# Mixture of experts: 24 block slots in place of 32, with the emptier half of the experts two to a block

**Profile.** One profiled execution on the slowest core, in us unless ns is written; L12 is line 12 of the kernel. 1 busy time (PEld: TensorE's weight loads), 2 busy tenths in 40 slices (PEclk: granted clock), 3 DMA queues, 4 the chain that ended last, 5 costly groups with the idle time before them and its releaser, 6 DMA issues.

```text
span 2719.6 us, 29892 instructions
## 1 busy us (share of the span) xinstructions
PE 2491.4 (92%) x10224; PEld 1400.3 (51%) x10240; DVE 1235.6 (45%) x2700; ACT 921.8 (34%) x1890; POOL 191.2 (7%) x371
## 2 busy tenths in 40 slices
PE   6999899789999999999589998997899999999994
PEld 3475344555665544454346743455566554444542
DVE  3434478866642411111333427788666323111115
ACT  2231379654541111111222215785555211111113
POOL 0000041000000000000200001310000000000002
PEclk9999999899999999999799999998999998999996
DMA  6100101401000399999511001113010005999975
GB/s 240 44 32 26 35 13 53 117 2 47 1 11 39 124 376 363 364 367 368 198 35 59 1 26 38 39 37 105 1 47 1 26 31 217 378 364 366 367 284 209
DMA packets 105712, 370.54 MB, mean 136 GB/s; under 512 B 20758, under 2 KB 40172, under 8 KB 81004
## 3 DMA queue, kind: packets, MB, share of 16 engines
q1 hardware_dynamic: 91760, 318.54, 32.4%
q0 software_dynamic: 13824, 50.34, 4.8%
HBM read 304.42 MB, written 64.30 MB: 136 GB/s over the span
## 4 chain that ended last, share of the span: by engine, by line
PE 71%; DVE 12%; issue 8%; ACT 6%; POOL 1%; PEldq 1%; DMA 1%; PEld 1%; DVEq 0%; ACTq 0%; SPq 0%; POOLq 0%
PE bank L1203 16%; PE bank L771 10%; PE bank L1220 8%; PE bank L1121 8%; PE bank L851 6%; PE bank L760 5%; PE bank L774 5%; PE bank L883 4%; ACT group_arena L1479 3%; DVE group_arena L1944 2%; DVE residual L2300 1%; PE bank L1189 1%; PE bank L1138 1%; PE bank L1195 1%; DVE group_arena L1719 1%
## 5 line engine op out<-in xcount | busy, mean ns | idle before, releaser
L771 PE MATMUL bank<-w_ring,normed_cols 128*128 128x260 f32 (+4 forms) x1280 | 436.8, 493 | 10.5 <-ACT heads_cols L1504 8.7
L771 PEld LDWEIGHTS bank<-w_ring,normed_cols 128*128 128x128 f32 x1280 | 239.1, 193 | 181.0 <-issue 154.1
L774 PE MATMUL bank<-normed_cols,w_ring 128*128 128x512 f32 x640 | 282.8, 601 | 7.3 <-ACT group_arena L1381 6.4
L760 PE MATMUL bank<-ident,group_arena 128*128 128x128 f32 (+1 forms) x1200 | 182.7, 295 | 113.9 <-DVE group_arena L1719 90.7
L1220 PE MATMUL bank<-heads_cols,group_arena 128*128 128x512 f32 x512 | 231.8, 595 | 2.8 <-DVE group_arena L2260 2.8
L1203 PE MATMUL bank<-w_ring,group_arena 128*128 128x512 f32 x512 | 225.2, 593 | 3.5 <-ACT group_arena L1618 3.5
L760 PEld LDWEIGHTS bank<-ident,group_arena 128*128 128x128 f32 (+1 forms) x1200 | 146.4, 150 | 158.2 <-issue 79.5
L1121 PE MATMUL bank<-w_ring,heads_cols 128*128 128x512 f32 x512 | 225.5, 595 | 2.0 <-DVEq L255 2.0
L1203 PE MATMUL bank<-normed_cols,group_arena 128*128 128x512 f32 x512 | 224.9, 592 | 0.0
L2260 DVE COPY group_arena<-bank 128x256 f32<-128x256 f32 x64 | 27.1, 424 | 395.4 <-PE bank L1210 395.4
L774 PEld LDWEIGHTS bank<-normed_cols,w_ring 128*128 128x128 f32 x640 | 122.3, 193 | 160.3 <-issue 152.1
(11 more groups left out here) (325 smaller groups left out, 3188.1 us busy)
## 6 DMA issues: line engine op xcount, KB each, us to landing
heads_cols<-in_expert_w_down SPq DMA_DIRECT2D x64, 1024.0 KB, 8.9
w_ring<-in_expert_w_gate SPq DMA_DIRECT2D x32, 1024.0 KB, 10.1
w_ring<-in_expert_w_up SPq DMA_DIRECT2D x32, 1024.0 KB, 15.0
normed_cols<-in_expert_w_gate SPq DMA_DIRECT2D x32, 1024.0 KB, 10.3
normed_cols<-in_expert_w_up SPq DMA_DIRECT2D x32, 1024.0 KB, 14.4
expert_rows<-group_arena SPq DMA_DIRECT2D x64, 512.0 KB, 9.1
w_ring<-in_w_in SPq DMA_DIRECT2D x6, 2048.0 KB, 9.1
expert_rows<-heads_cols SPq DMA_DIRECT2D x1, 8192.0 KB, 27.7
```

Of the source, the lines that this page charges most:

```text
L760: last = pe.transpose(bank(4 + r % 2)[0:rows, col:col + src.shape[0]], src, ident[0:src.shape[0], 0:src.shape[0]])
L771: m = pe.matmul(out[:, 0:width], HT[:, k, part * P:(part + 1) * P], w, start=(k == 0), stop=(k == K - 1))
L774: m = pe.matmul(out[0:width, :], w, HT[:, k, part * HALF:(part + 1) * HALF], start=(k == 0), stop=(k == K - 1))
```

**Timings so far.**

| what | before |
|---|---|
| median of 3 executions | 2718.68 us (2718.23 to 2719.2) |
| span of the profiled execution | 2719.6 us |
| TensorE busy | 2491.4 us, 92% |
| VectorE, ScalarE, GpSimd busy | 1235.6, 921.8, 191.2 us |
| chain of waits, share of TensorE | 71% |
| expert weights moved | 64 x 3 loads of 1024 KB |
| expert results stored | 64 x 512 KB |
| rows gathered for experts | 64 x 512 KB (128 rows of 4 KB) |
| DMA of the program | 370.54 MB |

**Task.**

```python
def hier_moe(h, w_rg, b_rg, w_re, b_re, w_gate, w_up, w_down):     # h: 1024 x 1024
    ...                                                            # best group of 4, best 2 of its 8 experts
    n_assign = t * MOE_TOPK                                        # 2048 assignments, 32 experts
    ...
    def expert_block(args):
        xb, e = args                                               # w_gate, w_up: 1024 x 256; w_down: 256 x 1024
        return (jax.nn.silu(xb @ w_gate[e]) * (xb @ w_up[e])) @ w_down[e]

    ys = lax.map(expert_block, (xs, block_e)).reshape(n_slots, d)
    return jax.ops.segment_sum(ys * slot_w[:, None].astype(ys.dtype), slot_tok, num_segments=t)
```

**Change tried.** The experts are ranked by their token counts, with experts 0 and 1 always given ranks 0 and 1. Ranks 0 to 15 get a block of 128 slots each. Ranks 16 to 31 get 64 slots each, two experts to a block. What does not fit goes to the list of further blocks, as before. The 8 groups of four experts become 8 groups of three units: two blocks of one expert and one block of two. In a block of two, each matmul is issued once for each expert, on 64 stationary columns and into one half of the output partitions, with that expert's weights as the moving operand. SyncE reads the expert of each rank from the table just computed. The activation buffers have three sets in place of two.

```diff
+QUAD_UNITS = 3
+QUAD_SINGLES = QUAD_UNITS - 1
+UNITS = QUADS * QUAD_UNITS
+BLOCKS = UNITS + OVER
...
+        UNIT_W = ((0,), (1,), (2, 3))
...
                 for w in range(2):
                     load_gu(w, w)
                     load_dn(w, w)
-                sp.wait_ge(p2v, 4)
+                def chosen_expert(rank):
+                    return sp.value_load(order_i[0:1, bass.ds(rank, 1)], min_val=0, max_val=EXPERTS - 1)
+
+                sp.wait_ge(order_ready, 1)
+                first_pair = [chosen_expert(SINGLES + i) for i in range(2)]
+                load_gu(first_pair[0], 2)
+                load_dn(first_pair[0], 2)
                 for s in range(2):
                     sp.wait_ge(xg_in[s], 16)
-                for w in range(2, NW):
-                    load_gu(w, w)
-                    load_dn(w, w)
...
+                load_gu(first_pair[1], 3)
+                load_dn(first_pair[1], 3)
...
                 with sp.Fori(0, QUADS - 1) as quad:
...
+                    for i, ws in enumerate(UNIT_W):
+                        u = quad * QUAD_UNITS + i
+                        next_ranks = [quad * 2 + (2 + w) if i < QUAD_SINGLES else quad * 2 + (SINGLES + w) for w in ws]
+                        which = [chosen_expert(rank) for rank in next_ranks]
+                        settled(sp, gu_done, u + 1)
+                        for w, e in zip(ws, which):
+                            load_gu(e, w)
+                        settled(sp, dn_done, u + 1)
+                        for w, e in zip(ws, which):
+                            load_dn(e, w)
+                        store_y(u, unit_block(quad, i), i)
...
+                def places():
+
+                    row = ones_h[0:EXPERTS, :]
+                    pe.matmul(bank(0)[:, 0:EXPERTS], expert_h[0:EXPERTS, :], at_rank, start=True, stop=True)
...
+                keep_busy(WAIT_ORDER)
+                pe.wait_ge(v2p, 6)
+                places().then_inc(p2v, 1)
...
+                def gate_up(u, ws, s, n):
+                    pe.wait_ge(x_lo, u + 1)
+                    pe.wait_ge(x_hi, u + 1)
+                    for w in ws:
+                        pe.wait_ge(gu_in[w], 32 * n)
                     for k in range(K):
-                        m = pe.matmul(bank(2 + s)[:, :], xgT[:, s, k, :], Wgu[w][:, :, k, :], start=(k == 0), stop=(k == K - 1))
+                        for i, w in enumerate(ws):
+                            rows = rows_of(ws, i)
+                            m = pe.matmul(gu_bank(s)[rows, :], xgT[:, s, k, rows], Wgu[w][:, :, k, :],
+                                          start=(k == 0), stop=(k == K - 1))
                     m.then_inc(gu_done, 1)
...
                     for h in range(2):
                         for k in range(2):
-                            m = pe.matmul(bank(6 + h)[:, :], aT[:, s, k, :], Wd[w][:, k, h * HALF:(h + 1) * HALF],
-                                          start=(k == 0), stop=(k == 1))
+                            for i, w in enumerate(ws):
+                                rows = rows_of(ws, i)
+                                m = pe.matmul(bank(6 + h)[rows, :], aT[:, s, k, rows], Wd[w][:, k, h * HALF:(h + 1) * HALF],
+                                              start=(k == 0), stop=(k == 1))
...
                 dve.wait_ge(p2v, 5)
...
+                held = bank(3)[0:EXPERTS, 0:EXPERTS]
+                chain(dve.scalar_tensor_tensor(key_row, held, float(EXPERTS), key_bias[0:EXPERTS, :], ALU.mult, ALU.add))
+                chain(dve.scalar_tensor_tensor(key_junk, key_row, 1.0, ident[0:EXPERTS, 0:EXPERTS], ALU.mult, ALU.mult,
+                                               accum_out=key_col))
+                chain(dve.tensor_scalar(key_junk, key_row, key_col, 0.0, ALU.is_gt, ALU.add, accum_out=rank_col))
+                chain(dve.tensor_scalar(base_tmp, rank_col, float(HALF_P), float(SINGLES * HALF_P), ALU.mult, ALU.add))
+                chain(dve.scalar_tensor_tensor(base_col, rank_col, float(P), base_tmp, ALU.mult, ALU.min))
+                chain(dve.tensor_scalar(low_col, rank_col, float(SINGLES), float(HALF_P), ALU.is_ge, ALU.mult))
+                chain(dve.tensor_scalar(base_diag, ident_h[0:EXPERTS, 0:EXPERTS], base_col, None, ALU.mult))
+                chain(dve.tensor_scalar(low_diag, ident_h[0:EXPERTS, 0:EXPERTS], low_col, None, ALU.mult))
+                chain(dve.tensor_scalar(at_rank, iota_e[0:EXPERTS, :], rank_col, None, ALU.is_equal))
+                dve.sem_inc(v2p, 1)
+
+                dve.wait_ge(p2v, 6)
+                chain(dve.tensor_copy(order_i, bank(0)[:, 0:EXPERTS]))
+                dve.sem_inc(order_ready, 1)
```

More of the change, by code:

```diff
@@ L228, in trunk @@
         tile_root = sem("tile_root")
-        xg_in = [sem("xg_in0"), sem("xg_in1")]
+        order_ready = sem("order_ready")
+        xg_in = [sem(f"xg_in{i}") for i in range(QUAD_UNITS)]
         gu_in = [sem(f"gu_in{i}") for i in range(NW)]
@@ L243, in trunk @@
         y_hi = sem("y_hi")
-        y_out = [sem("y_out0"), sem("y_out1")]
+        y_out = [sem(f"y_out{i}") for i in range(QUAD_UNITS)]
         back_in = [sem(f"back_in{t}") for t in range(T)]
@@ L355, in trunk @@
         SLOTS = [(t, pair) for t in reversed(range(2, T)) for pair in range(IDX_HEADS // 2)]
-        UNITS = [(t, pair, c0, min(c0 + HALF, (t + 1) * P)) for t, pair in SLOTS for c0 in range(0, (t + 1) * P, HALF)]
+        IDX_UNITS = [(t, pair, c0, min(c0 + HALF, (t + 1) * P)) for t, pair in SLOTS for c0 in range(0, (t + 1) * P, HALF)]
         LATER_STEPS = [1 if t == T - 1 else 2 for t, _ in SLOTS]
@@ L480, in trunk @@
         iota_low = g(15200, EXPERTS)
-        past_own = g(15232, EXPERTS)
         tok_h = g(15264, T // 2, dt=F16)
+        key_bias = g(15296, EXPERTS)
+        minus_h = g(15328, P // 2, dt=BF16)
+        expert_h = g(15392, P // 2, dt=BF16)
+        key_row = g(15456, EXPERTS, parts=EXPERTS)
+        key_junk = g(15488, EXPERTS, parts=EXPERTS)
+        key_col, rank_col, base_tmp, base_col, low_col = (g(15520 + i, 1, parts=EXPERTS) for i in range(5))
+        base_diag, low_diag, at_rank = (g(15528 + 16 * i, EXPERTS // 2, dt=BF16, parts=EXPERTS) for i in range(3))
+        order_i = g(16760, EXPERTS, dt=I32)
         ROUTED = ((0, 4), (4, 6), (6, T))
-        WAIT_CHOICE, WAIT_TABLES, WAIT_ROWS = 14, 26, 28
+        WAIT_CHOICE, WAIT_ORDER, WAIT_TABLES, WAIT_ROWS = 14, 9, 24, 28
         Wgu = [buf.rearrange("p a b -> p (a b)").rearrange("p (g k n) -> p g k n", g=2, k=K)
@@ L629, in _, with store_y @@
-                for w in range(NW):
-                    store_y(EXPERTS - NW + w, w % 2)
+                load_gu(first_pair[1], 3)
+                load_dn(first_pair[1], 3)
+                def store_y(u, block, s):
+                    sp.wait_ge(y_lo, u + 1)
+                    settled(sp, y_hi, u + 1)
+                    sp.dma_start(ys_dram[bass.ds(block * P, P), :], yb[:, s, :]).then_inc(y_out[s], 16)
+                with sp.Fori(0, QUADS - 1) as quad:
+                    for i, ws in enumerate(UNIT_W):
[9 more added lines that the diff above has]
+                        store_y(u, unit_block(quad, i), i)
@@ L633, in _ @@
+                for i in range(QUAD_UNITS):
+                    store_y(UNITS - QUAD_UNITS + i, unit_block(QUADS - 1, i), i)
                 n_over = sp.value_load(over_i[0:1, 0:1], min_val=0, max_val=OVER)
@@ L711, in _ @@
                 pool.wait_ge(idx_ready, 1)
[L712 to L715, removed]
+                for u in range(UNITS):
+                    s = u % QUAD_UNITS
+                    at = unit_block(u // QUAD_UNITS, s)
+                    if u >= QUAD_UNITS:
+                        pool.wait_ge(x_turned, u - QUAD_UNITS + 1)
                     pool.indirect_dma_start(
                         out=xg[:, s, :], out_offset=None, in_=h2_dram,
-                        in_offset=bass.IndirectOffsetOnAxis(ap=idx_i[:, e:e + 1], axis=0)).then_inc(xg_in[s], 16)
+                        in_offset=bass.IndirectOffsetOnAxis(ap=idx_i[:, at:at + 1], axis=0)).then_inc(xg_in[s], 16)
                 pool.wait_ge(idx_ready, 2)
@@ L731, in _ @@
                             in_offset=bass.IndirectOffsetOnAxis(ap=idx_cur, axis=0)).then_inc(xg_in[0], 16)
-                        settled(pool, y_out[0], (j + (EXPERTS // 2 + 1)) * 16)
-                for s in range(2):
-                    pool.wait_ge(y_out[s], 16 * (EXPERTS // 2))
+                        settled(pool, y_out[0], (j + (QUADS + 1)) * 16)
+                for s in range(QUAD_UNITS):
+                    pool.wait_ge(y_out[s], 16 * QUADS)
                 for t in range(T):
@@ L1041, in index_unit @@
                 def index_unit(u):
-                    t, pair, c0, c1 = UNITS[u]
+                    t, pair, c0, c1 = IDX_UNITS[u]
                     n = lg.next()
@@ L1068, in _ @@
                 step = 0
-                for u, (t, pair, _, c1) in enumerate(UNITS):
+                for u, (t, pair, _, c1) in enumerate(IDX_UNITS):
```

(73 more changed lines are left out.)

181 lines of the change are left out of this document (92 added, 89 removed).

**Forecast.** TensorE was taken to bound the expert stage, and the DMA after the change. 2719 - 117 (groups) + 7 (ranking) + 20 (one further block) = 2629 us; an even chance of no such block gave 2618 us, range 2570 to 2680.

**Effect.** New time over old: 0.9446, so faster.

| what | before | after |
|---|---|---|
| median | 2718.45 us (2715.93 to 2719.2, 4 runs) | 2566.47 us (2559.61 to 2573.52, 4 runs) |
| span of the profiled execution | 2719.6 us | 2557.8 us |
| TensorE busy | 2491.4 us, 92% | 2312.9 us, 90% |
| chain of waits, share of TensorE / DMA | 71% / 1% | 62% / 8% |
| DMA of the program | 370.54 MB | 353.79 MB |

The ratio of after to before is 0.9446, 95% interval 0.9429 to 0.9464: 152 us less, where 100 us less had been forecast. The profiled execution of the changed kernel took 2559.61 us, the shortest of its four.

The account below looks back on a forecast made before the run.

Parts of the forecast that it names:

- the overlap: Expert stage, TensorE: the column halves of a block of two overlap, so a pair costs one block, 11.5 us.
- the next bound: Expert stage after the change: DMA becomes the bound, 15.7 MB per four experts at 417 GB/s, 37.7 us.
- the term for the group: Expert stage: four experts take 38.5 us, 7.3 us less; over 8 groups and 2 layers 117 us less.
- The surcharge of 0.8 us for unevenness: Expert stage: allowance for uneven single and double loads, taking four experts from the DMA's 37.7 us to 38.5 us.
- The further blocks: After the last unit: experts ranked 16 and lower with over 64 tokens, about 20 us each; one block put in.
- The forecast's way to a slower end: Counts near 64 in both layers send seven or more experts to further blocks, 7 x 20 us, giving 2750 us.
- The ranking: Added to each layer: about ten dependent VectorE operations and a TensorE round trip, some 3.5 us, 7 us in all.
- the two bounds' rows: Expert stage, four experts after the change: TensorE needs 34.4 us, the DMA 37.7 us.

**Why the prediction missed its range.**

The forecast was 2618 us, between 2570 and 2680; measured were 2566.5 us. The direction was right, and so were the overlap and the next bound; the gain was put too low, 100 us against 152, because of one term.

**The main cause of the gain** is that TensorE runs the two experts of a shared block at the same time, one on each half of its columns. In the trace of the changed kernel 512 gate-and-up records on 64 stationary columns keep TensorE busy for 113.4 us, 512 records on full width for 227.5 us. With the halves given up and everything else of the change kept, the kernel took 2707.0 us beside 2716.8 us of the kernel before: 2707.0 - 2566.5 = 140 us of the gain are this overlap, and the fewer gathers, stores and transposes leave about 10 us after the cost of the ranking is paid. That is one run, and the changed kernel's own executions spread over 14 us; the trace agrees, as four experts took 45.8 us before, 44.7 us in that run, and 35.0 or 37.2 us with the overlap. The forecast took a pair at the price of one block, from attention's records at 67 ns for 128 columns where full width would take 110 ns, and that held: 7.09 us for the pair against 7.13 us for one. The Trainium skill, "TensorE: Matmul & The Clock Gate", Part 3 on packing small matmuls, gives 2.38 times for three column tiles of 32 columns; this trace shows 2.0 times for two of 64.

**That the DMA becomes the next bound** held as well. Four experts, one group of the loop, were forecast at 15.7 MB and 417 GB/s; the fourth to the seventh of a layer's eight groups moved that much at 422 GB/s in 37.2 us. With each result stored a second time the same groups took 41.0 us at 423 GB/s and the kernel 2616.6 us; with half of the down weights left out they took 35.0 us and the kernel 2549.35 us. The Trainium skill, "DMA: Bandwidth & Descriptors", Specifications, gives a ceiling of 435 GB/s of the fabric; 422 to 423 GB/s is the highest steady rate in these traces. The forecast had read the 368 GB/s of the kernel before, at a busy share of 1.00, as a rate that TensorE's pace allowed and not as a full DMA, and that reading was the right one.

**The step that failed is the term for the group**: "with some unevenness between single and double loads I take 38.5 us: 7.3 us less, over 8 groups and 2 layers 117 us". It measured 155 us, by the stage's own start and end. Two things were wrong in it. The surcharge of 0.8 us for unevenness had no row behind it, and the groups that wait for weights take 37.2 us without any. And one bound was put over all eight groups, while the bound changes within the stage. The weights of the first three experts are asked for 15 us before the first product starts, so the DMA has a lead, and the first three groups run at TensorE's 35.0 us; the fourth to the seventh wait for weights; the last has no wait either. Four groups 10.8 us and four 8.6 us shorter than 45.8 us are 77.6 us a layer, which is what the stage shows (77.7 us). With the 38.5 us the forecast had 58 us a layer. Of the 38 us between 117 and 155, the surcharge makes 0.8 x 16 = 13 us, the eight groups at TensorE's pace 2.7 x 8 = 22 us, and the rate of 422 in place of 417 GB/s 0.5 x 8 = 4 us.

**The further blocks**, which an expert of the shared blocks needs when it has over 64 tokens, were charged with about 10 us, half of one at 20 us. None ran. The size of that term was wrong too, and in the other direction: with the ranks reversed, so that 27 further blocks ran, each cost 33.6 us. The forecast's way to a slower end asked for seven such blocks; against the gain that was measured, 152 / 33.6 = 4.5, five would have been enough.

**The ranking** was forecast at 3.5 us a layer, 7 us in all; the way from the last router matmul to the first gate-and-up product grew by 4.7 and 3.0 us, 7.7 us in all. The size of the term was right. The new dependent chain itself takes 3.0 us: VectorE starts it at 934.47 us and reaches the work that was there before at 937.44 us. What the other 1.7 us of the first layer are isn't shown.

The measured time lies 3.5 us below the range. The range was set around a sum that had the surcharge and the blocks in it; the plain sum of the two bounds' rows, 34.4 and 37.7 us for four experts, would have given 8 x 2 x (45.8 - 37.7) = 130 us from the DMA's bound alone, and about 2596 us.

**What to carry to other kernels.**

Where a stationary operand has half of its columns empty, two products with different weights can share TensorE at the price of one, if they write different halves of the partitions and are interleaved in the queue. Then sum the bytes against a rate taken from a stretch in which the DMA was behind, not from the steady state. Let each bound rule only the groups in which it is the later one, and count what is loaded ahead. And price the fallback path by its own chain: one pass of a serial loop cost 33.6 us here, three times a block's 35.0 / 3 = 11.7 us in the pipelined stage.

**What the runs showed of the hardware.**

Matmuls on the two column halves overlap not only with their neighbour. With 16 records of one half ahead of 16 of the other, 32 records took 12.3 us (28 record times of 0.44 us); in runs of 8 they took 9.0 us (20), in runs of 4, in the down product, 16 records took 3.7 us (8), and alternating by 2, 32 took 7.1 us (16). All four fit a reach of about four records across the switch. What limits the reach isn't shown. The Trainium skill, "TensorE: Matmul & The Clock Gate", Part 3, has matmuls start and end strictly in program order. By that rule the second half's first record would overlap only the last one of the first half, which gives 31 record times for 16 and 16; the 28 that were measured, and 7 weight loads in three steps where they otherwise come one by one, don't agree, and the measurement decides.

The DMA's busy share does not tell a full DMA from one that waits for buffers: it read 1.00 at 368 GB/s, 1.00 at 389 GB/s (half of the down weights) and 1.02 at 422 GB/s.

TensorE's mean granted clock was 0.70, between its levels of 1.2 and 2.4 GHz, over the loop of further blocks, in which TensorE stood idle for 15 us ahead of each pass; gate and up took 9.9 us there in place of 7.1 us. In the pass looked at its weight loads stood 0.85 us apart up to 1333.9 us and 0.43 us apart from 1334.5 us on, at granted clocks of 0.50 and 1.00, the lower level and then the upper one.
